# Regrouping the layout bounce of a state-space branch in an eight-core encoder layer

### What is the reference?

```python
def s5_mixer(xb, ...):            # xb: (B, L, 512); 32 groups of 16 channels, 64 complex states each
    u = xb.reshape(bsz, length // CHUNK, CHUNK, S5_GROUPS, S5_GROUP_DIM)
    ...                           # per chunk: bu = u @ bb, associative scan, carry from chunk to chunk
    y = einsum(xr, cr) - einsum(xi, ci) + df * u_c
    y = jax.nn.gelu(y)
    y = y * jax.nn.sigmoid(y @ w_glu + b_glu)
    return y

def hybrid_layer(x, ...):
    h = rms_norm(x, norm1_g)
    u_a, v_a, x_b, g_a, g_b = split(h @ w_in)
    y_a = gmlp_mixer(u_a, v_a, ...)          # layer norm of gelu(v), 128-frame blocks mixed by W_s
    y_b = s5_mixer(x_b, ...)
    merged = sigmoid(g_a) * (y_a @ w_branch_a) + sigmoid(g_b) * (y_b @ w_branch_b)
    x = x + merged @ w_out
    h2 = rms_norm(x, norm2_g)
    return x + (silu(h2 @ w_ffn_gate) * (h2 @ w_ffn_up)) @ w_ffn_down
```

### What was edited?

The 512 state-space channels are put in another order (`S5_ORDER`, on the host, in the columns and rows of the weights), so that `U` is read as 128 contiguous rows by one DMA and `Y` is written as 128 contiguous rows by one DMA. The pieces of 64 elements are now on the other side of each bounce: in the write of `xt_d` and in the read of `y_d`. All of these DMAs are issued by SyncE. `xB` of the next tile is computed ahead of `v`, and its weights are loaded ahead of `v`'s. For the preceding tiles the four squares, the four transposed blocks and the row maps are each grouped; `R` of a tile is interleaved with the transposes of the tile five ahead; and the table transposes and the bias product come after preceding tile 2 instead of 4. The counts of ring slots and PSUM banks are changed to fit (not shown).

```diff
@@ -36,8 +36,8 @@
 Y_AFTER = (9, 13, 17, 21)
 
 
-OUT_ORDER = (("wo", 0), ("wo", 1), ("wo", 2), ("n", 0), ("wo", 3), ("n", 1), ("v", 0), ("n", 2), ("v", 1), ("n", 3),
-             ("v", 2), ("v", 3), ("xB", 0))
+OUT_ORDER = (("wo", 0), ("wo", 1), ("wo", 2), ("n", 0), ("wo", 3), ("n", 1), ("xB", 0), ("n", 2), ("v", 0), ("n", 3),
+             ("v", 1), ("v", 2), ("v", 3))
 
 
 class Alloc:
...
@@ -92,8 +92,10 @@
 
     w_d = nc.dram_tensor("w_d", [NSLOT, 128, 4160], BF16).ap()
 
-    xt_d = nc.dram_tensor("xt_d", [2, 4, 128, 8, 64], BF16).ap()
-    y_d = nc.dram_tensor("y_d", [2, 32, 16, 8, 64], BF16).ap()
+
+
+    xt_d = nc.dram_tensor("xt_d", [2, 8, 128, 4, 64], BF16).ap()
+    y_d = nc.dram_tensor("y_d", [2, 128, 32, 64], BF16).ap()
 
     k_dt = nc.dram_tensor("k_dt", [16, 32, 256], BF16).ap()
 
...
@@ -542,19 +548,27 @@
 
             sync.wait_ge(A_xt, 4 * i + 4)
             if i >= 2:
-                sync.wait_ge(L_u, 128 * (i - 1))
-            sync.dma_start(out=xt_d[i % 2].rearrange("j p s c -> p j (s c)"), in_=XT[:, :, :]).then_inc(S_xt, 16)
+                sync.wait_ge(L_u, 16 * (i - 1))
+            sync.dma_start(out=xt_d[i % 2].rearrange("s p j c -> p j s c"),
+                           in_=XT.rearrange("p j (s c) -> p j s c", c=64)).then_inc(S_xt, 16)
 
         def chunks_in(i, U):
 
             sync.wait_ge(S_xt, 16 * (i + 1))
-            if i:
-                sync.wait_ge(L_u, 128 * i)
-            if i >= NU:
+            if NU <= i <= NTILES:
                 sync.wait_ge(E_R, 4 * (i - NU) + 4 if i < NTILES else 4 * 5)
-            for s in range(8):
-                sync.dma_start(out=U[16 * s:16 * s + 16, :, :],
-                               in_=xt_d[i % 2, :, :, s, :].rearrange("j (g h) c -> h (j g) c", h=16)).then_inc(L_u, 16)
+            sync.dma_start(out=U.rearrange("p g c -> p (g c)"),
+                           in_=xt_d[i % 2].rearrange("s (h q) j c -> (s h) (q j c)", q=8)).then_inc(L_u, 16)
+
+        def chunks_back(tt):
+
+            sync.wait_ge(A_y, 4 * tt + 4)
+            if tt >= 2:
+                sync.wait_ge(L_yt, 16 * (tt - 1))
+            sync.dma_start(out=y_d[tt % 2], in_=Ye(tt)).then_inc(S_ye, 16)
+            sync.wait_ge(S_ye, 16 * (tt + 1))
+            sync.dma_start(out=yT(tt).rearrange("p j (s c) -> p j s c", c=64),
+                           in_=y_d[tt % 2].rearrange("(s h) (q j) c -> (h q) j s c", h=16, j=4)).then_inc(L_yt, 16)
 
         for i in range(NTILES + 1):
             if i + 2 < NTILES:
...
@@ -608,6 +622,7 @@
         sync.dma_start(out=gfb, in_=norm_f_g.partition_broadcast(128)).then_inc(L_gb2, 16)
         for h in range(6):
             keep("f", h)
+        chunks_back(0)
         keep("glu")
         for tt in range(NTILES):
             if tt:
...
@@ -626,17 +641,26 @@
             if tt:
                 take(tt, "wo", 1)
             if tt < LAST:
-                load(tt + 1, "v", 0)
+                load(tt + 1, "wB")
             if tt == 0:
                 take(tt, "wo", 1)
             if tt < LAST:
-                load(tt + 1, "v", 1)
-                load(tt + 1, "wB")
+                for h in range(2):
+                    load(tt + 1, "v", h)
+            if tt == 0:
+                chunks_out(NTILES + 1, XT_own(1))
+                chunks_in(NTILES + 1, U_own(1))
             for fc in range(6):
                 take(tt, "g", fc)
+                if fc == 1 and 0 < tt < LAST:
+                    chunks_in(NTILES + tt + 1, U_own(tt + 1))
                 take(tt, "u", fc)
+                if fc == 0 and 0 < tt < LAST:
+                    chunks_out(NTILES + tt + 1, XT_own(tt + 1))
             for h in range(2):
                 for i in range(3):
+                    if (h, i) == (1, 2) and tt < LAST:
+                        chunks_back(tt + 1)
                     load(tt, "d", h, i)
             if tt < LAST:
                 load(tt + 1, "glu")
...
@@ -689,15 +713,15 @@
         g.wait_ge(P_set, 5)
         for i in range(NTILES):
             for b in range(4):
+                norm(4 * i + b)
+            for b in range(3):
                 n = 4 * i + b
-                norm(n)
-                if b < 3:
-                    g.wait_ge(P_n, n + 1)
-                    if n >= 4:
-                        g.wait_ge(E_n, n - 3)
-                    g.wait_ge(L_x[i % 2][b], 16 * (i // 2 + 1))
-                    g.tensor_scalar(out=hb[:, b, :], in0=xb2[:, i % 2, b, :], scalar1=rs_n[:, b:b + 1], scalar2=None,
-                                    op0=ALU.mult).then_inc(P_hb, 1)
+                g.wait_ge(P_n, n + 1)
+                if n >= 4:
+                    g.wait_ge(E_n, n - 3)
+                g.wait_ge(L_x[i % 2][b], 16 * (i // 2 + 1))
+                g.tensor_scalar(out=hb[:, b, :], in0=xb2[:, i % 2, b, :], scalar1=rs_n[:, b:b + 1], scalar2=None,
+                                op0=ALU.mult).then_inc(P_hb, 1)
             if 1 <= i <= 6:
                 convert(("d", (i - 1) // 3, (i - 1) % 3))
             if i == 2:
...
@@ -870,7 +894,7 @@
 
 
         pe.wait_ge(L_id, 32)
-        for i in range(5):
+        for i in range(3):
             prev_tile(i)
         pe.wait_ge(V_mr, 1)
         for u in range(8):
@@ -884,12 +908,17 @@
             free(("bias", h))
             pe.matmul(bank(("bias", h)), ones_bf, wsT[:, 4 * h:4 * h + 4, :].rearrange("p g i -> p (g i)"),
                       start=True, stop=True).then_inc(E_bias, 1)
+        for i in range(3, 5):
+            prev_tile(i)
         pe.wait_ge(A_Rd, 8)
         for i in range(NTILES):
-            if i + 5 < NTILES:
-                prev_tile(i + 5)
             for q in range(4):
                 R(i, q, U_prev[i])
+                if i + 5 < NTILES:
+                    transpose_norm(4 * (i + 5) + q)
+            if i + 5 < NTILES:
+                pe.wait_ge(A_ev, 4 * (i + 5) + 4)
+                xB(i + 5, wBg)
             if i == 3:
                 pe.wait_ge(V_om, 1)
                 pe.wait_ge(V_tab, 1)
...
@@ -1072,19 +1101,6 @@
             a.wait_ge(E_mA, 8 * tt)
             for j in range(4):
                 xB_out(i, j, XT_own(tt))
-            a.wait_ge(A_xt, 4 * i + 4)
-            a.wait_ge(L_u, 128 * (i - 1))
-            a.dma_start(out=xt_d[i % 2].rearrange("j p s c -> p j (s c)"), in_=XT_own(tt)[:, :, :]).then_inc(S_xt, 16)
-
-        def load_U(tt, s0):
-
-            i = NTILES + tt
-            a.wait_ge(S_xt, 16 * (i + 1))
-            if s0 == 0:
-                a.wait_ge(L_u, 128 * i)
-            for s in range(s0, s0 + 4):
-                a.dma_start(out=U_own(tt)[16 * s:16 * s + 16, :, :],
-                            in_=xt_d[i % 2, :, :, s, :].rearrange("j (g h) c -> h (j g) c", h=16)).then_inc(L_u, 16)
 
         def Y_out(tt, q):
             a.wait_ge(E_y, 4 * tt + q + 1)
@@ -1094,14 +1110,6 @@
 
         def gelu_glu(tt):
 
-            a.wait_ge(A_y, 4 * tt + 4)
-            if tt >= 2:
-                a.wait_ge(L_yt, 16 * (tt - 1))
-            for s in range(8):
-                a.dma_start(out=y_d[tt % 2, :, :, s, :].rearrange("g h c -> h g c"),
-                            in_=Ye(tt)[16 * s:16 * s + 16, :, :]).then_inc(S_ye, 16)
-            a.wait_ge(S_ye, 128 * (tt + 1))
-            a.dma_start(out=yT(tt), in_=y_d[tt % 2].rearrange("(j g) h s c -> (g h) j (s c)", g=8)).then_inc(L_yt, 16)
             a.wait_ge(L_yt, 16 * (tt + 1))
             for j in range(4):
                 a.activation(out=XT_own(tt)[:, j, :].rearrange("p (n s c) -> p n s c", s=8, c=16),
@@ -1162,20 +1170,21 @@
         def prev_out(i):
 
             for b in range(4):
+                if i + 1 < NTILES:
+                    prev_square(i + 1, b)
+                else:
+                    norm1_square(0, b)
+            for b in range(4):
                 if i:
                     norm_out(4 * i + b, hTa, E_x, 4 * i)
                 else:
                     norm_out(4 * i + b, hTa)
-                if i + 1 < NTILES:
-                    prev_square(i + 1, b)
-                else:
-                    norm1_square(0, b)
+            if i + 1 < NTILES:
+                prev_scale(i + 1)
             if i:
                 a.wait_ge(S_xt, 16 * i)
             for j in range(4):
                 xB_out(i, j, XT_prev)
-                if j == 0 and i + 1 < NTILES:
-                    prev_scale(i + 1)
 
         for b in range(4):
             prev_square(0, b)
...
@@ -1188,14 +1197,14 @@
         a.wait_ge(L_bc, 16)
         a.activation(out=Z1, in_=C1, func=AF.Copy, scale=sgn).then_inc(A_C, 1)
         a.activation(out=Z2, in_=C2, func=AF.Copy, scale=-1.0).then_inc(A_C, 1)
-        for i in range(5):
+        for i in range(3):
             prev_out(i)
         for u in range(8):
             a.wait_ge(E_mr, u + 1)
             mr = bank(("MR", u)).rearrange("p (g c) -> p g c", c=128)
             a.activation(out=R3[:, 4 * u:4 * u + 4, 0:128], in_=mr, func=AF.Copy).then_inc(A_R, 1)
```

(39 more changed lines are left out.)

### What did one profiled run look like?

One profiled execution on the slowest core, in us unless ns is written; L12 is line 12 of the kernel. 1 busy time (PEld: TensorE's weight loads), 2 busy tenths in 40 slices (PEclk: granted clock), 3 DMA queues, 4 the chain that ended last, 5 costly groups with the idle time before them and its releaser, 6 DMA issues.

```text
span 2248.9 us, 33901 instructions; the slowest of 8 cores (2199.7 to 2248.9 us)
## 1 busy us (share of the span) xinstructions
PE 1950.2 (87%) x10780; PEld 946.8 (42%) x10980; DVE 1135.7 (51%) x2083; ACT 666.8 (30%) x1131; POOL 248.0 (11%) x389
## 2 busy tenths in 40 slices
PE   2555667583999899989999999999999999899897
PEld 1232533231444444444444444444444444444443
DVE  7627668422627371728173817362547254534522
ACT  5543222230133322341234114411441144113211
POOL 5742000110001000110011001100110011000000
PEclk9777588896999999999999999999999999999999
DMA  7987499676955446542655365535544554355332
GB/s 184 197 168 144 69 188 242 155 158 164 237 185 188 150 137 201 207 150 96 207 204 184 105 200 205 171 111 181 201 173 139 178 202 174 113 178 177 127 139 110
DMA packets 179290, 376.59 MB, mean 167 GB/s; under 512 B 114096, under 2 KB 126768, under 8 KB 147760
## 3 DMA queue, kind: packets, MB, share of 16 engines
q1 hardware_dynamic: 102800, 325.12, 43.5%
q0 software_dynamic: 5040, 33.56, 10.0%
q10 hardware_dynamic: 71280, 15.74, 3.5%
HBM read 351.57 MB, written 62.13 MB: 184 GB/s over the span
## 4 chain that ended last, share of the span: by engine, by line
PE 70%; DMA 8%; DVE 7%; issue 5%; ACT 3%; SPq 2%; ACTq 2%; POOL 1%; DVEq 0%; POOLq 0%
PE ps L857 14%; PE ps L1012 13%; PE ps L988 12%; PE ps L995 11%; DMA xt_d<-arena 5%; PE ps L969 5%; PE ps L947 5%; SPq L556 2%; PE ps L954 2%; PE ps L789 2%; DMA arena<-xt_d 2%; ACTq L1086 1%; PE ps L847 1%; PE ps L798 1%; PE ps L777 1%
## 5 line engine op out<-in xcount | busy, mean ns | idle before, releaser
L857 PE MATMUL ps<-arena 128*128 128x512 bf16 x1496 | 341.2, 383 | 18.8 <-ACT arena L1131 8.9
L988 PE MATMUL ps<-arena 128*128 128x512 bf16 x1376 | 338.2, 386 | 4.3 <-ACT arena L1061 1.9
L995 PE MATMUL ps<-arena 128*128 128x512 bf16 x1369 | 331.6, 381 | 2.1
L1012 PE MATMUL ps<-arena 128*128 128x512 bf16 x1377 | 302.4, 379 | 1.6
L1732 DVE TENSOR_TENSOR arena<-arena,ps 128x512 bf16<-128x512 f32 x176 | 120.4, 686 | 296.5 <-PE ps L995 197.8
L1265 ACT ACTIVATE arena<-ps 128x512 f32<-128x512 f32 x176 | 104.4, 597 | 519.6 <-PE ps L988 418.1
L672 POOL TENSOR_TENSOR arena<-arena 128x1 f32<-128x1 f32 x160 | 51.0, 319 | 1669.3 <-ACT arena L1032 1523.9
L857 PEld LDWEIGHTS ps<-arena 128*128 128x128 bf16 x1536 | 149.2, 99 | 195.6 <-issue 27.2
L1032 ACT ACTIVATE arena<-arena 128x1024 bf16<-128x1024 f32 x160 | 169.2, 1058 | 163.7 <-DVE arena L1652 102.1
L995 PEld LDWEIGHTS ps<-arena 128*128 128x128 bf16 x1408 | 138.7, 99 | 169.4 <-issue 5.8
L1012 PEld LDWEIGHTS ps<-arena 128*128 128x128 bf16 x1408 | 137.2, 98 | 164.5
(11 more groups left out here) (149 smaller groups left out, 2084.1 us busy)
## 6 DMA issues: line engine op xcount, KB each, us to landing
arena<-w_d SPq DMA_DIRECT2D x193, 1024.0 KB, 6.1
arena<-w_f POOLq DMA_DIRECT2D x24, 1024.0 KB, 15.7
w_d<-arena SPq DMA_DIRECT2D x23, 1024.0 KB, 12.6
arena<-w_d SPq DMA_DIRECT2D x35, 512.0 KB, 4.7
arena<-x_prev SPq DMA_DIRECT2D x32, 512.0 KB, 15.2
arena<-x_own SPq DMA_DIRECT2D x32, 512.0 KB, 7.2
out<-arena SPq DMA_DIRECT2D x32, 512.0 KB, 2.9
arena<-w_d SPq DMA_DIRECT2D x16, 768.0 KB, 5.8
```

Source lines behind the costliest of these rows:

```text
L857: t = pe.matmul(bank(key), w[:, k, i * 128:(i + 1) * 128], hTa[:, k, :], start=(k == 0), stop=(k == 7))
L988: t = pe.matmul(bank(key), w[:, k, ff * 128:(ff + 1) * 128], hTb[:, k, :], start=(k == 0), stop=(k == 7))
L995: t = pe.matmul(bank(key), w[:, k, ff * 128:(ff + 1) * 128], hTb[:, k, :], start=(k == 0), stop=(k == 7))
L1012: t = pe.matmul(bank(("d", tt, h, b)), act[:, f, b * 128:(b + 1) * 128], w[:, fi, :], start=(f == 0), stop=(f == NF - 1))
```

### How fast was the old version?

| | before |
|---|---|
| time, median of 3 runs | 2377.55 us (2244.48 to 2562.14) |
| profiled execution, own time | 2250.89 us |
| its span (slowest core) | 2248.9 us; the 8 cores 2199.7 to 2248.9 us |
| mean granted TensorE clock of that core | 0.937 of full speed |
| PE (TensorE matmul) busy | 1950.2 us, 87% |
| DVE (VectorE) / ACT (ScalarE) busy | 1135.7 us, 51% / 666.8 us, 30% |
| chain that ended last | PE 70%, DMA 8%, DVE 7%, issue 5%, ACT 3% |
| in that chain, `xt_d` written / `U` read back | 5% / 2% |

### Faster or slower?

Change in run time: -3.5%.

The changed kernel takes 0.9653 of the time of the kernel before, 95% interval 0.9571 to 0.9735; from some 2240 us that is 78 us less. Its profiled execution took 2162.17 us (span of the slowest core 2160.2 us; the eight cores 2132.6 to 2160.2 us). The plain medians, 2204.85 and 2311.02 us, hold executions in which one die ran at a lower clock, which the ratio leaves out. The forecast was 2164 us.

A forecast was written before the change was run, and what follows sets the result against it. TensorE was taken to bound the own tiles (87% busy), so its waits counted: 2251 - 40 (settled tiles) - 22 (first boundary) - 25 (preceding tiles) = 2164 us, range 2105 to 2235 us.

The forecast's parts named there:

- Settled tiles: Own tiles after the first boundary: four v blocks before R remove six TensorE waits for U and slow matmuls after, 40 us.
- First boundary: Into own tile 0: the write of U's bounce starts some 16 us sooner, casts then limit; 22 of 44.6 us gained.
- Preceding tiles: Tiles before the own tiles: bias product after tile 2 lets VectorE's sums start with the first R, some 25 us sooner.
- about even in tile 0: Output bounce: stays off the path except in own tile 0, where it comes out about even; no time counted.
- The strongest way to the other side: Write's 4096 pieces in SyncE's queue land 15 us later per tile, about 80 among casts: about 2330 us; slower: 0.08.

### Why was the prediction right, and where a step of it was not?

The time was forecast at 2164 us and came out at 0.9653 of the time before, 2162 us in the profiled execution. The gain has three parts along TensorE's program (medians of the eight cores): 29.2 us up to the first input projection of own tile 0, 20.3 us from there to that tile's first down projection, and 28.8 us from there to the last tile's last down projection, 78.3 us together; the forecast had 25, 22 and 40, 87 us together.

The main cause in the own tiles is that SyncE issues the bounce, in line with its weight loads: with the input put behind the v blocks again and the bounce in its old nine DMAs, 19.7 of the 20.3 us and 21.3 of the 28.8 us stayed. The main cause in the preceding tiles is that R comes ahead of the next tile's projection: undoing that alone lost 19.8 of the 29.2 us.

That the number came within 2 us is partly luck. The forecast subtracted its 87 us from an execution of 2250.89 us, while the measured ratio goes from some 2240 us and comes to 78 us: a start about 10 us too high and a gain about 9 us too large cancelled.

**Settled tiles: forecast 40 us, measured 28.8, by another mechanism.** The forecast said that six waits of TensorE for U go because four v blocks now lie between the projection and R, with the bounce itself unchanged at 15 us. Two things failed.

The first is the size. It was read from core 4, the slowest of the profile, as 42.2 us in seven waits of about 6 us, six of them in settled tiles. One of the seven, the longest, stood in the preceding tiles (TensorE, start us, us; in brackets the idle time before):

```profile
217.78 0.21 PE L822 MATMUL ps<-arena 128*128 128x64 bf16 x1 [11.84 <-DMA arena<-xt_d]
```

The six settled waits make 30.4 us on core 4, and between 11 and 31 us on the eight cores. On core 4 the stretch from the first to the last down projection did shrink by 40.1 us (1625.6 to 1585.5), because about 10 us went besides the waits, where the forecast had allowed about 1 us per tile for slow matmuls. But no core had a longer stretch than core 4: the median of the cores fell from 1614.0 to 1585.2 us.

The second is the mechanism: the order was not needed. With the input put back behind v the stretch stayed at 1585.5 us, with the bounce put back to nine DMAs at 1585.1 us. Only with both back did it go to 1592.7 us. The other 21.3 us came with SyncE issuing the bounce. The reason is not ScalarE: in the kernel before, with ScalarE's issues untouched but SyncE's 1 MB weight loads held, from the third pair of FFN weights on, until U had landed, the stretch took 1593.8 us, and the whole time fell to 0.9904. So the pieces lost to weight loads in flight on the other queue. In SyncE's program the bounce stands ahead of the next loads, which are issued only behind it (with order and form both back, the eight reads at 942.72 us and the loads at 947.11). The Trainium skill, page "DMA: Bandwidth & Descriptors", section "Queues, rings and completion order", says that each DMA engine takes turns between the queues that have work for it; the trace agrees so far as it goes: in one settled tile the bounce took 15.4 us with 1.82 MB of loads beside it and 11.1 us with none. Order and form are each a further reserve; either of them is enough for the last 7.5 us.

**First boundary: forecast 22 us, measured 20.3, again without the order.** The forecast halved the 44.6 us wait because the bounce would start 16 us sooner and the casts of tile 0's weights would then become the limit. The casts did: in the changed kernel the FFN products wait 21.6 us for casts on the slowest core, and with the input behind v again TensorE waits 18.7 us for U there, yet the first down projection starts within 2 us of the changed kernel's. But the earlier start was not needed: with the input behind v and the bounce in its old form, this stretch took 269.1 us, against 268.5 in the changed kernel and 288.8 before. What went is most of the 39.18 us that the write took among the casts: issued by SyncE in the same form and order, it landed after 14.6 us on the slowest core. Why, no run shows; the one that held the weight loads left tile 0 as it was.

**Preceding tiles: forecast 25 us, measured 29.2, the weight on the wrong half.** The forecast argued from VectorE's 47.34 us wait for the bias product and let R follow "without the table transposes in its way". The early bias product is worth less: with the tables put back behind tile 4, VectorE waited 38.24 us for it again, and the first input projection of own tile 0 came only 8.7 us later. What binds is where TensorE puts R. With R behind the whole next tile again and the bias product still early, VectorE merely waited 50.40 us for R instead, and 19.8 us were lost. The two waits lie one behind the other, so the early product pays only once R is early too: with R late, own tile 0's input projections began at 302.0 us with it, and at 304.0 with all of the regrouping undone, which is 21.8 us behind the changed kernel. The other 7.4 us are not shown to be gained at all, since the code of the kernel before reached this mark at 311.4 us in one run and at 305.4 in another.

**The output bounce "about even in tile 0"** held: 16.2 us before (395.34 to 411.57 us), 14.8 us after (364.47 to 379.23 us).

**The strongest way to the other side**, small pieces stuck behind SyncE's weight loads, did not come. In SyncE's program the bounce is issued ahead of the loads that could delay it: the write at 916.03 us had one load beside it and U was there before R needed it at 943.56. Among the casts, where the forecast feared 80 us more, the write landed after 13.4 us. No run put the bounce behind the loads, so what that would have cost stays open.

### What carries over to other kernels?

A small transfer that an engine waits for can gain from being issued on the queue that also carries the bulk loads, ahead of them, or from holding the loads until it has landed: holding them, in the kernel before, was worth 1% of the time. Before an order is credited for a wait that went, put back each part by itself and then both: here order and form each looked useless alone, because another part already covered the wait. A long idle row names what an engine waited for first, not what it would wait for next: look for the next releaser (here R) before the whole row is counted as gain. And a sum of waits over the whole span should be split by where they stand before it is shared out among the tiles: here one wait of 11.84 us belonged to another stage.

### What did the runs show of the hardware that was not expected?

The same eight reads and one write, issued in the same time by ScalarE (1.94 and 2.78 us, then 1.93 and 2.69 us for the reads), took 15.4 or 11.1 us from the first issue to their use, in one settled tile each, by whether 1 MB loads were in flight on the other queue. Over the six settled tiles of the slowest core the range was 11.9 to 18.7 us in the kernel before and 10.9 to 13.7 us with the loads held. The single write of 4096 pieces of 128 bytes on SyncE's queue landed after 5.5 us in a settled tile (916.03 to 921.55 us) and its read after another 5.5 us, against 3.7 us for the write in pieces of 1 KB (990.20 to 993.91 us). Together that is 11.0 us, with one weight load between them, where the old form on the same queue took 10.7 us to its use (939.38 to 950.09 us): the form moved time from the read to the write, but did not take much away.
